# Compressing key blocks in four 32-column groups of TensorE, summed by a selector product

**Trace summary.** The page is one execution under the profiler, slowest core; times in us unless marked ns, Lnnn a source line. Parts: engine busy times, 40 slices in busy tenths (PEclk is TensorE's granted clock), DMA queues, the critical chain, the costliest instruction groups (busy, mean ns, idle before and its releaser), DMA issues.

```text
span 1401.9 us, 17391 instructions
## 1 busy us (share of the span) xinstructions
PE 1377.1 (98%) x6525; PEld 1126.9 (80%) x6525; DVE 809.0 (58%) x890; ACT 680.4 (49%) x875; POOL 37.6 (3%) x100
## 2 busy tenths in 40 slices
PE   8999999999999999999999999999999999999997
PEld 6888888888888888888877788888787678888886
DVE  5555566664455655444578754546676457664553
ACT  5444464454444644444467644445663455543442
POOL 2000000000000000000001100000000000000000
PEclk9999999999999999999999999999999999999999
DMA  8655656545566554555651365565553153565540
GB/s 284 211 196 188 211 180 210 176 140 182 197 190 225 180 180 150 181 190 195 242 173 54 105 210 181 190 198 202 188 180 121 61 183 120 184 235 182 180 165 30
DMA packets 160236, 247.09 MB, mean 176 GB/s; under 512 B 9086, under 2 KB 104504, under 8 KB 160184
## 3 DMA queue, kind: packets, MB, share of 16 engines
q1 hardware_dynamic: 160072, 246.33, 53.0%
q10 hardware_dynamic: 112, 0.05, 0.0%
HBM read 245.30 MB, written 1.05 MB: 176 GB/s over the span
## 4 chain that ended last, share of the span: by engine, by line
PE 96%; ACT 2%; DVE 1%; issue 0%; POOL 0%; DMA 0%; POOLq 0%; ACTq 0%; DVEq 0%
PE GU L556 15%; PE GU L558 15%; PE GU L557 15%; PE DD L556 11%; PE DD L558 11%; PE DD L557 11%; PE GU L621 4%; PE TB L593 3%; PE TB L749 2%; PE GU L628 2%; PE GU L1214 1%; ACT xh L1525 1%; PE DD L1184 0%; PE GU L1448 0%; PE GU L1451 0%
## 5 line engine op out<-in xcount | busy, mean ns | idle before, releaser
L2114 DVE TENSOR_TENSOR wlo<-raw,whi 128x2048 fp32r<-128x2048 f32 x224 | 509.3, 2281 | 272.7 <-ACT whi L1513 272.5
L1513 ACT ACTIVATE whi<-raw 128x2048 fp32r<-128x2048 f32 x223 | 424.3, 1908 | 176.5 <-PE DD L558 166.5
L556 PE MATMUL GU<-whi,xh 128*128 128x512 f32 (+1 forms) x944 | 372.5, 395 | 0.5 <-DVE hid L2231 0.5
L558 PE MATMUL GU<-whi,xl 128*128 128x512 f32 (+1 forms) x944 | 366.8, 389 | 0.0
L557 PE MATMUL GU<-wlo,xh 128*128 128x512 f32 (+1 forms) x944 | 365.8, 388 | 0.0
L558 PEld LDWEIGHTS GU<-whi,xl 128*128 128x128 f32 x944 | 177.2, 188 | 37.3
L556 PEld LDWEIGHTS GU<-whi,xh 128*128 128x128 f32 x944 | 177.3, 188 | 36.5 <-issue 2.1
L557 PEld LDWEIGHTS GU<-wlo,xh 128*128 128x128 f32 x944 | 177.5, 188 | 34.4
L556 PE MATMUL DD<-whi,hth 128*128 128x512 f32 x496 | 194.8, 393 | 0.0
L558 PE MATMUL DD<-whi,htl 128*128 128x512 f32 x496 | 193.2, 390 | 0.0
L557 PE MATMUL DD<-wlo,hth 128*128 128x512 f32 x496 | 193.0, 389 | 0.0
(11 more groups left out here) (297 smaller groups left out, 1091.5 us busy)
## 6 DMA issues: line engine op xcount, KB each, us to landing
raw<-in_w_ffn_down SPq DMA_DIRECT2D x88, 512.0 KB, 4.4
raw<-in_w_ffn_gate SPq DMA_DIRECT2D x86, 512.0 KB, 4.0
raw<-in_w_ffn_up SPq DMA_DIRECT2D x86, 512.0 KB, 5.0
raw<-in_w_ff SPq DMA_DIRECT2D x64, 512.0 KB, 4.3
raw<-in_w_in SPq DMA_DIRECT2D x40, 512.0 KB, 4.5
raw<-in_w_conv_in SPq DMA_DIRECT2D x24, 512.0 KB, 4.8
raw<-in_w_kv SPq DMA_DIRECT2D x16, 512.0 KB, 4.8
raw<-in_w_conv_out SPq DMA_DIRECT2D x8, 512.0 KB, 4.9
```

What stands on the lines that cost most here:

```text
L556: pe.matmul(dst, h, w_h, start=start, stop=False)
L558: return pe.matmul(dst, l, w_h, start=False, stop=stop)
L1513: nc.scalar.activation(whi[s][:, 0:size], raw[s][:, 0:size], ACT.Copy).then_inc(hi_done[s], 1)
L2114: nc.vector.tensor_tensor(wlo[s][:, 0:size], raw[s][:, 0:size], whi[s][:, 0:size].bitcast(F32), ALU.subtract).then_inc(lo_done[s], 1)
```

**Starting point.**

| what | value |
|---|---|
| median of 3 runs | 1403.17 us (1402.65 to 1404.88) |
| profiled execution | 1403.62 us, span 1401.9 us |
| TensorE matmul busy | 1377.1 us (98%) |
| VectorE busy | 809.0 us (58%) |
| ScalarE busy | 680.4 us (49%) |
| chain that ended last | TensorE 96%, ScalarE 2%, VectorE 1% |
| granted TensorE clock | 0.999 of full speed |

**Reference program.**

```python
n_cmp = (s - CMP_LEN) // CMP_STRIDE + 1          # 15 blocks
blk_idx = np.arange(n_cmp)[:, None] * CMP_STRIDE + np.arange(CMP_LEN)[None, :]

def compress(tok, pe, w1, w2):
    blocks = tok[:, blk_idx] + pe[None, None, :, None, :]
    flat = blocks.transpose(0, 1, 3, 2, 4).reshape(bsz, n_cmp, G, CMP_LEN * HD)   # 15 x 2 rows of 2048
    return (jax.nn.gelu(flat @ w1) @ w2).transpose(0, 2, 1, 3)                    # w1: 2048 x 256, w2: 256 x 64

kc = compress(kc_tok, pe_k, w1_k, w2_k)
vc = compress(vc_tok, pe_v, w1_v, w2_v)
...
p_c = masked_softmax(jnp.einsum('bghqd,bgcd->bghqc', qb, kc), cmp_end[None, :] <= t[:, None])
o_c = jnp.einsum('bghqc,bgcd->bghqd', p_c.astype(vc.dtype), vc)
```

**Patch.** The products of a compression go in turn to output rows 0, 32, 64 and 96 of the bank, each group of rows with its own accumulation of four products. ScalarE copies the 128 x 256 bank, and a matmul with a 128 x 32 selector (four identity matrices of 32 stacked) adds the four groups and transposes in one. The GELU is applied after that, on the way to the buffers that the second layer reads, and VectorE's copy for the values goes to ScalarE. The order around these steps on TensorE and ScalarE moves a little.

```diff
--- before.py
+++ after.py
@@ -227,6 +227,7 @@
         rs = sb("rs", [P, 40])
         r8 = sb("r8", [P, TT])
         nhalf = sb("nhalf", [P, 16])
+        quads = sb("quads", [P, 32])
         GU = ctx.enter_context(nc.psum_tensor("GU", [P, 2, 512], F32))
         DD = ctx.enter_context(nc.psum_tensor("DD", [P, 4, 512], F32))
         TB = ctx.enter_context(nc.psum_tensor("TB", [P, 2, 512], F32))
@@ -413,7 +414,7 @@
         pflat = psc[:, :, :].rearrange("p b n -> p (b n)")
         csc, pc, pcT = pflat[:, 0:240], pflat[:, 240:480], pflat[0:120, 480:736]
         merged = tmp[:, :, :]
-        o4, gel = P3(C_V, 256), P3(C_V + 256, S)[0:2 * NCMP, :, :]
+        o4, parts = P3(C_V, 256), P3(C_V + 256, S)
         gate_cols = P3(C_GATE, 24)
 
         def qT2(j, lo_, n_):
@@ -443,7 +444,7 @@
         attn_ready, am_ready, kv_ready, st_ready = (sem(x_) for x_ in ("attn_ready", "am_ready", "kv_ready", "st_ready"))
         ho_ready, ho_copied, hss_ready, hr_ready, ya_ready = (sem(x_) for x_ in ("ho_ready", "ho_copied", "hss_ready", "hr_ready", "ya_ready"))
         red_ready, trig_ready, rope_ready, ffk_ready = (sem(x_) for x_ in ("red_ready", "trig_ready", "rope_ready", "ffk_ready"))
-        gelu_ready, cmp_ready, kcT_ready, vbd_ready = (sem(x_) for x_ in ("gelu_ready", "cmp_ready", "kcT_ready", "vbd_ready"))
+        parts_ready, cmp_ready, kcT_ready, vbd_ready = (sem(x_) for x_ in ("parts_ready", "cmp_ready", "kcT_ready", "vbd_ready"))
         csc_ready, cmx_ready, cexp_ready, pc_ready = (sem(x_) for x_ in ("csc_ready", "cmx_ready", "cexp_ready", "pc_ready"))
         oc_ready, yb_ready = sem("oc_ready"), sem("yb_ready")
         UNITS = 8
@@ -1211,14 +1212,20 @@
                     pe.wait_ge(loaded[e.slot], 32 * (e.raw_before + 1))
                     pe.wait_ge(ffk_ready, i + 1)
                     for k in range(8 * half, 8 * half + 8):
-                        mm = pe.matmul(GU[0:2 * NCMP, i, 0:256], f_[:, k, :, :].rearrange("p g c -> p (g c)"),
-                                       view(raw[e.slot], e)[:, k % 8, :], start=(k == 0), stop=(k == 15))
+                        r0 = 32 * (k % 4)
+                        mm = pe.matmul(GU[r0:r0 + 2 * NCMP, i, 0:256], f_[:, k, :, :].rearrange("p g c -> p (g c)"),
+                                       view(raw[e.slot], e)[:, k % 8, :], start=(k < 4), stop=(k >= 12))
                     mm.then_inc(lo_done[e.slot], 1)
 
-                def hidden_fill(i):
-
-                    pe.wait_ge(gelu_ready, i + 1)
-                    bank_transposes(i, [(32 * hh, gel[:, i, hh * P:(hh + 1) * P]) for hh in range(2)])
+                def hidden_sums(i):
+
+                    pe.wait_ge(parts_ready, i + 1)
+                    pe.wait_ge(t_used[i], n.t[i])
+                    for hh in range(2):
+                        mm = pe.matmul(TB[:, i, 32 * hh:32 * hh + 30], parts[:, i, hh * P:(hh + 1) * P], quads[:, 0:2 * NCMP],
+                                       start=True, stop=True)
+                    mm.then_inc(t_ready[i], 1)
+                    n.t[i] += 1
 
                 def keys_of_blocks():
 
@@ -1332,13 +1339,13 @@
                 scores(4)
                 probs_t(3, 1)
                 compress(1, 0)
-                hidden_fill(0)
                 compress(1, 1)
                 values(3)
+                hidden_sums(0)
                 scores(5)
-                pe.wait_ge(gelu_ready, 2)
+                pe.wait_ge(parts_ready, 2)
                 win(9, "a0")
-                hidden_fill(1)
+                hidden_sums(1)
                 scores(6)
                 probs_t(4, 0)
                 win(9, "a1")
@@ -1922,16 +1929,24 @@
                     act.wait_ge(t_ready[c], spot(base, f"T{u}{c}"))
                     nc.scalar.activation(at[:, u % 2, 3 * P * c:3 * P * (c + 1)], TB[:, c, 0:3 * P], ACT.Copy).then_inc(t_used[c], 1)
 
-                def gelu(i):
+                def parts_copy(i):
 
                     e = ent[seg["cmp"] + 2 * i + 1]
                     act.wait_ge(lo_done[e.slot], e.raw_before + 1)
-                    nc.scalar.activation(gel[:, i, :], GU[0:2 * NCMP, i, 0:S], ACT.Gelu_apprx_tanh).then_inc(gelu_ready, 1)
-
-                def hidden_copy():
+                    nc.scalar.activation(parts[:, i, :], GU[:, i, 0:S], ACT.Copy).then_inc(parts_ready, 1)
+
+                def gelu_keys():
                     act.wait_ge(t_ready[0], spot(base, "gtk"))
-                    nc.scalar.activation(g1k, TB[:, 0, 0:64].rearrange("p (h n) -> p h n", h=2)[:, :, 0:30], ACT.Copy)\
+                    nc.scalar.activation(g1k, TB[:, 0, 0:64].rearrange("p (h n) -> p h n", h=2)[:, :, 0:30], ACT.Gelu_apprx_tanh)\
                         .then_inc(t_used[0], 1)
+
+                def gelu_values():
+                    act.wait_ge(t_ready[1], spot(base, "gtv"))
+                    for hh in range(2):
+                        ins = nc.scalar.activation(g1x[:, hh, :, :, :], TB[:, 1, 32 * hh:32 * hh + 30]
+                                                   .rearrange("p (g c) -> p g c", g=2).unsqueeze(2).broadcast_to([P, 2, 4, 15]),
+                                                   ACT.Gelu_apprx_tanh)
+                    ins.then_inc(t_used[1], 1)
 
                 def kc_block_copy():
                     act.wait_ge(t_ready[0], spot(base, "W2"))
@@ -1987,16 +2002,17 @@
                 exps(3)
                 probs(2, 1)
                 probs(3, 0)
-                gelu(0)
+                parts_copy(0)
                 split_to(win_at(9) + 1)
                 probs(3, 1)
+                parts_copy(1)
                 split_to(win_at(9) + 1 + 1)
-                gelu(1)
                 exps(4)
+                gelu_keys()
+                gelu_values()
                 split_to(win_at(10) + 1)
-                hidden_copy()
+                exps(5)
                 split_to(win_at(10) + 1 + 1)
-                exps(5)
                 probs(4, 0)
                 kc_block_copy()
                 split_to(seg["branch"] + 0 + 1)
@@ -2300,6 +2316,8 @@
 
                 dve.wait_ge(cols_ready, 2)
                 nc.vector.tensor_scalar(gsub, col2[:, R_SUB:R_SUB + 1], 1.0 - LAMBDA_INIT, None, ALU.mult).then_inc(gsub_ready, 1)
+                dve.wait_ge(const_ready, 1)
+                nc.vector.tensor_reduce(quads[:, :], ident[:, :].rearrange("p (q r) -> p r q", q=4), AX.X, ALU.add)
 
             def dve_cu(g):
 
@@ -2661,14 +2679,6 @@
                     yv = heads_of(unit(u)[1])
                     chain(nc.vector.tensor_tensor(yv, yv, o4[:, b, :].rearrange("p (i t d) -> p i t d", i=2, t=TT), ALU.add))
 
-                def hidden_copies():
-
-                    dve.wait_ge(t_ready[1], spot(base, "gtv"))
-                    for hh in range(2):
-                        ins = nc.vector.tensor_copy(g1x[:, hh, :, :, :], TB[:, 1, 32 * hh:32 * hh + 30]
-                                                    .rearrange("p (g c) -> p g c", g=2).unsqueeze(2).broadcast_to([P, 2, 4, 15]))
-                    ins.then_inc(t_used[1], 1)
-
                 def block_values_diag():
 
                     dve.wait_ge(t_ready[1], spot(base, "VC"))
@@ -2793,7 +2803,6 @@
                 split_to(win_at(9) + 1 + 1)
                 maxima(5)
                 split_to(win_at(10) + 1)
-                hidden_copies()
                 split_to(win_at(10) + 1 + 1)
                 maxima(6)
                 split_to(seg["branch"] + 0 + 1)
```

**After the run.** About level: a run takes 0.35% less time than it did.

The changed kernel takes 1399.06 us (median of 20 runs, 1395.27 to 1403.54), the kernel before 1403.26 us (20 runs, 1402.28 to 1409.42): the ratio is 0.9965, 95% interval 0.9956 to 0.9975. So 4.2 us arrived of the 8.4 us forecast.

What follows compares the result with a forecast made beforehand. The prediction took TensorE to set the time where the change acts. 9.8 us from the four calls, less 0.4 for selector products and 1.0 for waiting, gives 8.4 us saved, thus 1394.8 us, range 1393.0 to 1399.0.

Steps and rivals of the forecast that it cites:

- The overlap of column groups: In both compressions, products sent to four column groups run at once, so a call takes 1.1 us instead of 3.64.
- The selector product that adds the groups and transposes: After each compression, it replaces a pair of small transposes (0.23 us) at 0.45 us, 0.4 us more for both.
- The wait between the calls: Between the compression calls, the probability transposes may wait for ScalarE's exponentials; 1 us was allowed.
- The weights of the next projection: Ready at 1120.6 us, first used at 1127.04; they move earlier by about 2.5 us and stay ahead.
- Time taken out of TensorE's queue here should reach the end: TensorE runs through both compressions with hardly a gap, so time saved there should shorten the kernel: 8.4 us net.
- unless the next operands come late: The reservation on savings in the compressions reaching the end; only the 1 us allowed between the calls was priced.
- the GELU moves behind an exponential: On the way out of the compression, the GELU comes later while the copies keep their size; no time put on it.
- At the full clock: TensorE does 98% of the span's work overall at the full clock; no loss to a lower clock was put down.
- the four calls: The compression calls, 14.3 us in all before, give back 4 x 2.45 = 9.8 us.
- groups that overlap only in pairs: Alternative case for the compression: a call takes 1.8 us and the kernel is near 1397.5 us; no chance of its own.

**Why the prediction was right in its mechanism and short by half in what arrives.**

The main cause of the measured 4.2 us (1403.26 to 1399.06 us): the compression in four concurrent column groups gave TensorE 9.1 us, and later in the attention a new wait of TensorE and stretches at half the granted clock took about half of it back. The wait cost 1.7 us (the lead over the kernel before is 9.90 us at the projection and 8.19 us at the block keys behind it). The one run that kept its clock (0.999) took 1395.27 us, 7.5 us less than the kernel before at the same clock (1402.75 us, median of 26 runs), which is about the 9.1 us less the wait; the 3.8 us from there to the median come with a lower mean clock (0.996 or 0.997 in the runs around it). With one ScalarE copy moved forward and TensorE's idle time in the later softmax over the blocks filled by spare products, the same compression took 1394.25 us, against 1402.54 us for the kernel before with the same spare products: 8.3 us.

- **The overlap of column groups: right.** From products that write 64 output rows (four records in two halves in 0.37 us, two records in one half in 0.36) the prediction took it that four groups would run at once, and put a call at 1.1 us; it took 1.0 us up to the next start, 1.07 us in its own record, against 3.64 us before. With all products put back into one group, and all else kept, a call took 3.64 us again and the kernel 1407.14 us. The Trainium skill, "TensorE: Matmul & The Clock Gate", section "Measured speedup vs the span model", states a measured speedup of 2.38 times for three column groups at 512 columns; no run here has three. Four groups with plain fp32 products of 256 columns made a call 3.57 / 1.0 = 3.6 times as fast here.
- **The selector product that adds the groups and transposes: right.** It was put at 0.45 us in place of 0.23; the two took 0.42 and 0.36 us.
- **The wait between the calls: right.** One microsecond was allowed, and TensorE waited 1.08 us for unit 3's exponentials.
- **The weights of the next projection: right.** They stayed ahead; the projection began without a wait, 9.1 us earlier counted from the first call.
- **"Time taken out of TensorE's queue here should reach the end": this step failed.** The way was followed only up to the next projection. The prediction made one reservation, "unless the next operands come late", and saw that the GELU moves behind an exponential, but gave that no price. In fact the values' GELU now waits for the second selector product, and on ScalarE's queue a split of weights, a table load of 1.28 us, unit 5's exponentials and another split stood between it and the copy that TensorE needs ahead of the product of the block keys: a wait of 1.55 us that the kernel before doesn't have. It isn't a result of the faster compression, for with the products back in one column group it was still 1.42 us. Moving that one copy ahead of the exponentials removed it, with the half clock behind it, and the kernel took 1396.9 us; with the block softmax filled as well, the moved copy brought 2.2 us, from 1396.43 to 1394.25.
- **"At the full clock": this step failed too.** The clock of the profile before (0.999) was taken as given. In the changed kernel's profile the granted clock was at half for 3.3 us behind the 1.55 us wait, where products of 512 columns started 0.43 us apart instead of 0.23, and for some 10 us in the block softmax (the softmax over the compressed blocks, with the attention work around it), where the product of the block values took 3.78 us instead of 1.98; the two stretches cost 1.7 and 4.2 us of the lead over the kernel before. That profile is of one of the eight slower runs; the eleven around the median have 0.996 or 0.997, and no profile shows which stretch they lack. Only one of 20 runs kept 0.999. The half clock in the block softmax isn't new: a profile of the kernel before with a wait of 0.48 us put in ahead of the block keys (1408.20 us, clock 0.995) has it at the same place. What changed is how often it comes. With the block softmax filled by spare products, the median fell to 1396.43 us although work was added, and every run had 0.997 or 0.998.
- **The size.** The one run at 0.999, 1395.27 us, is half a microsecond above the forecast of 1394.8, but in part by luck: the four calls gave back 10.3 us where 9.8 were put down, the forecast starts from 1403.17 us where the kernel before takes 1402.75 at 0.999, and the wait of 1.7 us was missing from the sum. The measured median, 1399.06 us, lies right at the upper bound of the range, 1399.0, for a reason that the range was not made for: its upper part was held open by groups that overlap only in pairs (1397.5 us).

What stays open: the kernel before has the same waits in the block softmax (0.79, 0.75 and 0.47 us against 0.79, 0.73 and 0.47), yet 26 of its 40 runs kept 0.999, and only one of 20 of the changed kernel did. With the waits filled, all 12 runs of the kernel before and all six of the kernel with the moved copy have 0.998 or 0.999, and the profiles have no half clock in the block softmax, so the idle time there is needed for it; why the same waits bring it more often after the change is not shown. The kernel with the moved copy and unfilled waits kept 0.998 or 0.999 in three of six runs, which points to the earlier wait, but six runs are few. Nor is it shown what else the stretch behind the 1.55 us wait needs: with all products in one column group a wait of 1.42 us at the same place left the clock full. The changed kernel differs from that one in the concurrent products and in a wait of 1.08 us between the calls, and neither was tried alone.

**What to carry to other kernels.**

Products with few output rows (30 here) can be sent round four column groups when their sum is free to be formed afterwards; one small product with stacked identities adds the groups and transposes at once. When work leaves TensorE's queue, follow the queue past the place of the gain: look for the engine that now answers last (here a copy behind a table load and exponentials on ScalarE), and put what TensorE waits for ahead of what it doesn't. Short idle times of TensorE cost more than their length where the granted clock falls behind them (here waits of 0.79, 0.73 and 0.47 us and 4.2 us of half clock), so read the clock by stretch and by run, and compare runs at the same clock before judging a change of half a per cent.

**What the runs showed of the hardware that was not expected.**

On a TensorE that had been at full clock, a wait of 1.55 us was followed by 3.3 us at the lower of its two levels, 1.2 GHz, and three waits of 0.79, 0.73 and 0.47 us within 6 us had 10 us at that level around them. It is not so each time: behind a wait of 1.42 us and one of 1.08 us the clock stayed full, and the profile before has full clock through waits of 0.79, 0.75 and 0.47 us. Filling the three waits with spare products kept the clock full there, and spare products with no use made a kernel faster, 1399.06 to 1396.43 us.

512-column products started every 0.23 us at 2.4 GHz and every 0.43 us at 1.2 GHz. The Trainium skill, "TensorE: Matmul & The Clock Gate", section "Wait — 56ns, not 53.3ns?", states 426.7 ns from start to start for 512 columns at the lower level, and the 0.43 us of the trace agree.

Plain fp32 products in four column groups ran almost fully side by side: 16 records of 256 columns in 1.07 us, where one group alone needs 3.64 us.
